# A next tile's pre-norm moved into the current tile's interleaved stage, and two retention chunks put one after the other

### What does this kernel compute?

```python
h = _rmsnorm(x, g_pre_mix) * (1.0 + sc_m) + sh_m
proj = h @ w_in
q, k, v, g, a_val, a_gate, cb, cc, cx = jnp.split(proj, bounds, axis=-1)
q = _rope(q, pos); k = _rope(k, pos) * (RET_DK ** -0.5)
# chunk of 128 rows, one after the other, state s carried
scores = jnp.einsum('bnhd,bmhd->bhnm', qi, ki) * dmat[None]
o = (jnp.einsum('bhnm,bmhe->bnhe', scores, vi)
     + jnp.einsum('bnhd,bhde->bnhe', qi, s) * read_dec[None, :, :, None])
s = (s * chunk_dec[None, :, None, None]
     + jnp.einsum('bmhd,bmhe->bhde', ki * upd_dec[None, :, :, None], vi))
...
o_ret = _layernorm(o_ret, ...) * jax.nn.silu(g)
u = a_val * jax.nn.sigmoid(a_gate)
ua, buf_a_new = _causal_dwconv(u, buf_a, conv_a_w)      # width 31
o_a = jax.nn.silu(_layernorm(ua + conv_a_b, ...))
z = cc * cx
zc, buf_c_new = _causal_dwconv(z, buf_c, conv_c_w)      # width 3
o_c = cb * zc
mix = jnp.concatenate([o_ret, o_a, o_c], axis=-1) @ w_out
x = x + gt_m * _rmsnorm(mix, g_post_mix)
h = _rmsnorm(x, g_pre_ffn) * (1.0 + sc_f) + sh_f
f = (jax.nn.silu(h @ ffn_w1) * (h @ ffn_w3)) @ ffn_w2
x = x + gt_f * _rmsnorm(f, g_post_ffn)
```

### Which lines change?

The pre-norm becomes a generator. Only the first of a layer's four tiles runs it ahead of its projection; each of the others has had it issued as a fourth generator in the merged stage of the tile before, into one of two alternating buffers, with its sums in PSUM bank 0. The two retention chunks become one generator, the second after the first, on one set of buffers and banks; the second set is removed.

```diff
-        def pre_norm(xv_, N, sqv, key_sq, hv, key_h, rstd_ap, key_rstd, tmps_, key_tmp, A, B, col, is_tab):
+        def pre_norm(*a, **kw):
+            for _ in pre_norm_g(*a, **kw):
+                pass
+
+        def pre_norm_g(xv_, N, sqv, key_sq, hv, key_h, rstd_ap, key_rstd, tmps_, key_tmp, A, B, col, is_tab, bank=6):
             for k in range(KC):
                 act(sqv[:, k, :], xv_[:, k, :], AF.Square, ["xT"], [key_sq])
-            stats_rstd(sqv, N, rstd_ap, ones_d, key_sq, key_rstd)
+                if k % 2 == 1:
+                    yield
+            stats_rstd(sqv, N, rstd_ap, ones_d, key_sq, key_rstd, bank)
+            yield
             for k in range(KC):
+                if k % 2 == 0 and k > 0:
+                    yield
                 tp = tmps_[k % len(tmps_)]
                 tk = key_tmp + str(k % len(tmps_))
                 tt("dve", tp, xv_[:, k, :], rstd_ap, ALU.mult, ["xT", key_rstd], [tk])
...
-            pre_norm(xv_, T1, bufY, "bufY", bufX, "bufX", rstd1, "rstd1", [tmpA, tmpB], "tmp", TB["A_m"], TB["B_m"], 0, False)
-            fm_proj(l, bufX, "bufX", T1, lambda ch: u_ext[:, ch, 30:30 + T1], lambda ch: z_ext[:, ch, 2:2 + T1],
+            bufXs = [bufX, bufX2]
+            hX = bufXs[ti % 2]
+            hXk = "bufX%d" % (ti % 2)
+            if ti == 0:
+                pre_norm(xv_, T1, sqA, "sqA", hX, hXk, pnf[:, 0:T1], "pn_rstd", [pnf[:, T1:2 * T1], pnf[:, 2 * T1:3 * T1]],
+                         "pn_tmp", TB["A_m"], TB["B_m"], 0, False)
+            fm_proj(l, hX, hXk, T1, lambda ch: u_ext[:, ch, 30:30 + T1], lambda ch: z_ext[:, ch, 2:2 + T1],
...
             def gen_R(cc_):
-                B = SETS[cc_ % 2]
+                B = SETS[0]
...
-            merge([gen_R(0), gen_R(1), gen_CA(), gen_CC()], [0, 3, 0, 0])
-            wout_post(l, bufY, ["bufY", "bufY_r0", "bufY_r1", "bufY_a", "bufY_c"], T1, mo, "mo", bufX, "bufX", rstd1, "rstd1",
+            def gen_Rseq():
+                yield from gen_R(0)
+                yield from gen_R(1)
+
+            gl = [gen_Rseq(), gen_CA(), gen_CC()]
+            if ti + 1 < NH // T1:
+                tokn = slice((ti + 1) * T1, (ti + 2) * T1)
+                gl.append(pre_norm_g(xT[:, :, tokn], T1, sqA, "sqA", bufXs[(ti + 1) % 2], "bufX%d" % ((ti + 1) % 2),
+                                     pnf[:, 0:T1], "pn_rstd", [pnf[:, T1:2 * T1], pnf[:, 2 * T1:3 * T1]], "pn_tmp",
+                                     TB["A_m"], TB["B_m"], 0, False, bank=0))
+            merge(gl)
+            wout_post(l, bufY, ["bufY", "bufY_r0", "bufY_r1", "bufY_a", "bufY_c"], T1, mo, "mo", hX, hXk, rstd1, "rstd1",
                       [tmpA, tmpB], "tmp", 0, False, xv_)
```

More of the change, by code:

```diff
@@ L333, in build_program @@
         S_bf_l = [[sb("S_bf%d_%d" % (i, q), [128, 4, 128], BF16) for q in range(2)] for i in range(DEPTH)]
[L334 to L339, removed]
+        bufX2 = sb("bufX2", [128, KC, T1], BF16)
+        sqA = sb("sqA", [128, KC, T1], BF16)
+        pnf = sb("pnf", [128, 3 * T1])
         save_u = sb("save_u", [128, DEPTH, 2, 30], BF16)
@@ L443, in build_program, with stats_rstd @@
         P.barrier()
-        def stats_rstd(sqv, N, rstd_ap, ones, key_sq, key_rstd):
+        def stats_rstd(sqv, N, rstd_ap, ones, key_sq, key_rstd, bank=6):
+            bk = "ps%d" % bank
             for k in range(KC):
-                mm(psf[6][:, 0:N], ones[:], sqv[:, k, :], k == 0, k == KC - 1, [key_sq, "ones"], ["ps6"],
+                mm(psf[bank][:, 0:N], ones[:], sqv[:, k, :], k == 0, k == KC - 1, [key_sq, "ones"], [bk],
                    inc=(k == KC - 1))
-            rsqrt_eps(rstd_ap, psf[6][:, 0:N], 128, ["ps6"], key_rstd)
-        def pre_norm(xv_, N, sqv, key_sq, hv, key_h, rstd_ap, key_rstd, tmps_, key_tmp, A, B, col, is_tab):
+            rsqrt_eps(rstd_ap, psf[bank][:, 0:N], 128, [bk], key_rstd)
+        def pre_norm(*a, **kw):
+            for _ in pre_norm_g(*a, **kw):
+                pass
+        def pre_norm_g(xv_, N, sqv, key_sq, hv, key_h, rstd_ap, key_rstd, tmps_, key_tmp, A, B, col, is_tab, bank=6):
             for k in range(KC):
                 act(sqv[:, k, :], xv_[:, k, :], AF.Square, ["xT"], [key_sq])
-            stats_rstd(sqv, N, rstd_ap, ones_d, key_sq, key_rstd)
+                if k % 2 == 1:
+                    yield
+            stats_rstd(sqv, N, rstd_ap, ones_d, key_sq, key_rstd, bank)
+            yield
             for k in range(KC):
+                if k % 2 == 0 and k > 0:
+                    yield
                 tp = tmps_[k % len(tmps_)]
@@ L699, in gen_R @@
                 tsl = slice(cc_ * 128, (cc_ + 1) * 128)
-                tok_qkvg(l, lambda k: bufX[:, k, tsl], "bufX", 128, banks=(bq, bv, bg))
+                tok_qkvg(l, lambda k: hX[:, k, tsl], hXk, 128, banks=(bq, bv, bg))
                 yield
@@ L1007, in build_program @@
                 mset("dve", kTm, 0.0, ["kTm"])
-                mset("dve", bf16b[:, 1536:2048], 0.0, ["kTm_1"])
                 for idx_ in range(62):
```

### What does the profiler show before the change?

The page is one execution under the profiler, slowest core; times in us unless marked ns, Lnnn a source line. Parts: engine busy times, 40 slices in busy tenths (PEclk is TensorE's granted clock), DMA queues, the critical chain, the costliest instruction groups (busy, mean ns, idle before and its releaser), DMA issues.

```text
span 3548.7 us, 37660 instructions; the slowest of 8 cores (3527.8 to 3548.7 us)
## 1 busy us (share of the span) xinstructions
PE 1876.8 (53%) x12064; PEld 1054.5 (30%) x12064; DVE 1271.7 (36%) x2995; ACT 946.6 (27%) x1841; POOL 169.2 (5%) x180
## 2 busy tenths in 40 slices
PE   1133554499454452996445442179924544216994
PEld 1122332244132331442323321034413323103442
DVE  0024444311544444114344444332154444433114
ACT  0033333311233334111333331131123333113111
POOL 1100000011000000110000000001100000000110
PEclk9996776799776775998577675589967767557997
DMA  8981000266440001563710001135632000013562
GB/s 119 158 142 20 1 1 1 30 78 67 53 62 1 1 1 24 66 69 39 161 27 1 1 2 51 32 42 72 65 57 36 1 1 2 30 46 42 72 64 57
DMA packets 251614, 158.83 MB, mean 45 GB/s; under 512 B 94839, under 2 KB 246091, under 8 KB 250908
## 3 DMA queue, kind: packets, MB, share of 16 engines
q0 software_dynamic: 240384, 125.84, 28.5%
q1 hardware_dynamic: 11036, 30.58, 2.6%
HBM read 267.88 MB, written 14.35 MB: 80 GB/s over the span
## 4 chain that ended last, share of the span: by engine, by line
PE 44%; DVE 22%; ACT 15%; DMA 10%; issue 7%; DVEq 1%; ACTq 0%; SPq 0%; POOL 0%; POOLq 0%
PE ps L374 42%; ACT RCB L385 5%; DMA RCB<-ada_w 4%; DVE RCF L391 4%; DVE RCF L413 4%; DVE xT L400 3%; ACT L385 3%; ACT RB L385 3%; DMA RCB<-ffn_w 2%; DVE RCF L400 2%; DVE set1f L391 1%; ACT diagW L385 1%; ACT RCF L385 1%; PE ps L377 1%; DVE RCF L406 1%
## 5 line engine op out<-in xcount | busy, mean ns | idle before, releaser
L374 PE MATMUL ps<-RB,RCB 128*128 128x512 bf16 x4992 | 1103.6, 381 | 42.6 <-ACT RB L385 18.7
L374 PEld LDWEIGHTS ps<-RB,RCB 128*128 128x128 bf16 x4992 | 484.5, 98 | 621.9 <-issue 63.3
L374 PE MATMUL ps<-RCB,RB 128*128 128x256 bf16 x2304 | 336.7, 312 | 168.1 <-ACT RCB L385 149.7
L374 PEld LDWEIGHTS ps<-RCB,RB 128*128 128x128 bf16 x2304 | 244.5, 111 | 263.3 <-issue 202.2
L391 DVE TENSOR_TENSOR RB<-RCF,ps 128x512 bf16<-128x512 f32 x176 | 121.0, 688 | 499.4 <-PE ps L374 493.2
L406 DVE COPY RCF<-ps 128x256 f32<-128x256 f32 (+2 forms) x228 | 118.2, 518 | 466.6 <-PE ps L374 437.9
L385 ACT ACTIVATE RCF<-ps 128x512 f32<-128x512 f32 (+2 forms) x274 | 136.8, 501 | 509.1 <-PE ps L374 507.9
L417 POOL DMA_DIRECT2D RCB<-ffn_w x120 | 119.8, 999 | 2708.8 <-issue 1250.9
L413 DVE RECIPROCAL RCF<-RCF 128x256 f32<-128x256 f32 (+2 forms) x66 | 138.3, 2095 | 271.8 <-ACT RCF L385 271.5
L374 PE MATMUL ps<-RCB,ones_d 128*128 128x256 bf16 x256 | 46.4, 342 | 321.3 <-ACT RCB L385 321.3
L385 ACT ACT_TABLE_LOAD x100 | 128.3, 1283 | 324.2 <-DVE lnmv L541 113.6
(11 more groups left out here) (170 smaller groups left out, 1851.1 us busy)
## 6 DMA issues: line engine op xcount, KB each, us to landing
RCB<-ffn_w POOLq DMA_DIRECT2D x88, 512.0 KB, 5.8
RCB<-ada_w POOLq DMA_DIRECT2D x24, 1024.0 KB, 11.6
RCB<-ffn_w POOLq DMA_DIRECT2D x32, 704.0 KB, 7.9
RB<-w_in POOLq DMA_DIRECT2D x20, 1024.0 KB, 27.2
RCF<-xp SPq DMA_DIRECT2D x16, 512.0 KB, 4.1
RB<-w_out POOLq DMA_DIRECT2D x8, 1024.0 KB, 23.7
yp<-RCF SPq DMA_DIRECT2D x16, 512.0 KB, 2.7
RCF<-sret SPq DMA_DIRECT2D x2, 2048.0 KB, 8.1
```

The lines of the kernel that those rows point to most:

```text
L374: P.op("pe", lambda: nc.tensor.matmul(out, lhsT, rhs, start=start, stop=stop), r, w, inc)
```

### What were the times without the change?

| what | value |
|---|---|
| time, median of 3 runs | 3740.86 us (3545.45 to 3791.25) |
| profiled execution, its own time | 3550.3 us |
| span of the profiled core (slowest of 8) | 3548.7 us |
| PE busy | 1876.8 us (53%) |
| DVE busy | 1271.7 us (36%) |
| ACT busy | 946.6 us (27%) |
| chain that ended last | PE 44%, DVE 22%, ACT 15%, DMA 10%, issue 7% |

### What did the forecast say?

No engine was taken as full: a mixing-stage tile is a chain passing between PE, DVE and ACT. Saving 224 us and losing 104 us in the merged stage takes 3550 us to 3430 us, range 3350 to 3540 us.

### Did it help?

The kernel now needs 4.1% less time.

The kernel after took 3397.60 us (median of 10 runs), the kernel before 3544.82 us (10 runs); the ratio is 0.9592, with a 95% interval of 0.9577 to 0.9607. In some executions the cores of one die or of both run at a lower granted clock (0.76 against 0.79 in a run of the kernel after that took 3474.33 us), and the ratio leaves such slow runs out, as it does the 3740.86 us of before's first three. The profiled cores show the same difference: the medians of the two dies were 3531.3 and 3531.1 us, and are 3383.0 and 3384.4 us.

A forecast was written before the change was run, and what follows sets the result against it.

The forecast's parts named there:

- The sum: Whole kernel: 224 us saved against 104 us lost, -120 us on the profiled 3550 us, giving 3430 us.
- The saving: Start of 12 of 16 tiles: lone pre-norm (14.7 us) and projection's wait for post-norm (4 us) go, 224 us together.
- the projection's overlap with the post-norm: Between tiles: PE runs four of ten projection groups during the post-norm, until two wait for DVE; estimated at 4 us.
- The loss: Merged stage grows from 52.3 us to about 60 in 12 tiles and 54 in four: 104 us lost.
- some 34 us and 24 us: Merged stage: first chunk with convolutions and moved pre-norm about 34 us; a chunk alone 24 us.
- a projection at half clock: Second chunk's projection, after PE idles: half-speed clock at first costs some 2.5 us more than the warm 5.34 us.
- The serial order: Merged stage with serial chunks and no moved pre-norm: about 54 us, 2 us lost in each of four tiles.
- The strongest way to a slower kernel: Merged stage: serial chunks still take 36.9 us each, stage 74 us or more, 350 us lost, about 3675 us; slower: 0.08.

### Why was the prediction right?

**The sum.** Forecast were 120 us less (3550 to 3430); measured were 145 us less by the ratio (0.9592 of 3545 us), and 147 us less by the stages of all tiles in the traces, added up. The sign and the mechanism held: a tile saves the pre-norm that stood alone and pays part of it back in the merged stage, where the retention chunks and the convolutions run. What was paid back was put too high.

**The main cause is the prefetch of the pre-norm**, its issue in the stage of the tile before. With the prefetch alone and the chunks overlapped as before, the kernel took 0.9538 of the time before (0.9518 to 0.9559); with the serial chunks alone it took 0.9997 (0.9962 to 1.0031). Before, each tile began with a pre-norm that kept PE nearly idle for 14.7 us, and ACT stood idle 9.88 us before its squares, until the post-norm of the tile before had updated the residual. That update writes other columns than the squares read; the kernel tracks the residual as one buffer, and what a finer tracking alone would save was not run. Now 12 of 16 tiles find the pre-norm done.

**The saving, forecast as 18.7 us in each of 12 tiles, was 18.3 us.** From the post-norm's sums to the next retention projection it took 37.42 us on average, and takes 19.13 us: 219.5 us in all, against 224. The estimate that the projection's overlap with the post-norm gives 4 us was nearly right too: when the projection was made to wait for the post-norm, the way grew to 22.47 us, so the overlap is worth 3.3 us. PE does four of the projection's ten groups and then waits 6.18 us for DVE, the mechanism that was forecast.

**The loss, forecast as 8 us in 12 tiles and 2 us in four, was 6.5 us and nothing.** This is the mis-sized term, 104 us against 73 us (77.6 us in the 12 tiles, less 5 us gained in the last tiles' stage and in the output projections). The merged stage was put at 60 us with a prefetch and at 54 without; it took 58.57 and 51.92 us, against 52.10 and 52.03 us before. In the tile with a prefetch, the first chunk's part lasted 33.1 us and the second's 25.8 us, where some 34 us and 24 us plus 2.5 us for a projection at half clock had been estimated. In the tile without one they lasted 26.3 and 25.5 us. The slow projection is there: its first 5.5 us ran at a granted clock of 0.50, and its 24 matmuls took 6.9 and 8.1 us in the first two tiles of the kernel after, against 5.34 us at a granted clock of 1.00 in the kernel before.

**The two halves of the change pulled apart.** The serial order, forecast to be part of the price, costs nothing without a prefetch, but beside one it does: with the prefetch alone the stage took 56.70 us, with both 58.57. So of the 77.6 us lost, 55 us are the moved pre-norm's and 22 us the serial order's, and the kernel with the prefetch alone is the faster one, by 19 us by the ratios (0.9538 against 0.9592). The prediction priced the two halves as one and didn't ask what the prefetch alone would give.

**The strongest way to a slower kernel, each chunk keeping its 36.9 us when serial, didn't come about.** Alone, a chunk needs 25.5 us, and one beside the convolutions 26.3 us (a tile of the kernel after without a prefetch). The 36.9 us of before held the other chunk's steps, which stood between its own: with the order alone made serial the first chunk reached its final transposes in 25.9 us, and 26 + 25.5 us is the 52 us that two overlapped chunks took.

**What the moved work still costs.** About 15 us of pre-norm work per tile taken off the start put 6.7 us back into the stage, by the tiles of the kernel after with and without a prefetch (58.57 and 51.92 us). It was not hidden anywhere it was tried: beside overlapped chunks it added 4.6 us (56.70 against 52.10 us), beside the second serial chunk 7.7 us (59.73 against 52.05 us), and with its reciprocal issued three rounds later 6.8 us (58.70 against 51.91 us). In the tiles of the kernel after that were looked at closely, 5.5 us of it lie between the first chunk's state matmuls and its layer norm's activations (13.23 us with a prefetch, 7.75 without). The plainest wait there is the state update's, 4.6 us behind the pre-norm's reciprocal and products on DVE; but with the reciprocal three rounds later, which took that wait away, the stretch was still 12.63 us, because the activations now stood behind the pre-norm's on ACT. Whether another order of the steps would hide the work wholly stays open, since only these four were run.

### What carries over to other kernels?

When work that stood alone is moved beside a chain that passes between engines, price what comes back: here 15 us of it came back as 4.6 to 7.7 us, although in a tile without it DVE was busy only 26.6 and ACT 19.3 of 51.8 us. Overlapping two such chains may buy nothing, because each is stretched by the other's steps on engines that keep the order of issue (52.1 us overlapped, 51.5 in series); run the serial form once and compare. When a change has two halves, run each alone: here one made the whole gain and the other took 19 us of it back. Where one long tile loop has tiles with and without the moved work, the same trace already holds the experiment.

### What did the runs show that was not expected?

Without a prefetch, two retention chunks take the same time overlapped and serial, 52.1 and 51.5 us, although the second chunk's projection starts at a granted clock of 0.50 in the serial order and takes up to 8.1 us, against 5.34 us at a granted clock of 1.00 in the overlapped order. Beside a prefetch the overlapped order is the shorter one, 56.70 against 58.57 us; why stays open. And a wait that is plain in the trace, 4.6 us on the state update, was worth nothing when it was removed: the update then began 0.1 us after its matmuls, and the stage took 58.7 us, against 58.6 with the wait.
